# Scores on column halves of the array and inner products on row halves, 64 tokens at a time, in a gated recurrence

## The chip, the cores and the metric

The kernel runs on one core of one Trainium2 chip. The metric is the device time of one execution in microseconds (us). Before the change the median of three runs is 2944.78 us (2944.32 to 2950.28).

## The reference

One layer of a hybrid backbone is computed in float32 for 128 context tokens and 1024 latent tokens (1152 together) of width 1024. The layer normalises, projects to all its branches at once, runs grouped attention and a two-direction gated recurrence side by side, merges them, projects back, and then runs a convolutional feed-forward part.

The recurrence has 8 heads with keys and values 128 wide, and two directions. It walks over chunks of 64 tokens:

```python
def step(S, inp):
    qc, kc, vc, gc = inp
    b = jnp.cumsum(gc, axis=2)
    b_last = b[:, :, -1:, :]
    q_dec = qc * jnp.exp(b)
    k_dec = kc * jnp.exp(-b)
    scores = jnp.einsum("bhtk,bhsk->bhts", q_dec, k_dec) * causal
    o = jnp.einsum("bhts,bhsv->bhtv", scores, vc) + jnp.einsum("bhtk,bhkv->bhtv", q_dec, S)
    S_new = jnp.exp(b_last[:, :, 0, :])[..., None] * S + jnp.einsum("bhsk,bhsv->bhkv", kc * jnp.exp(b_last - b), vc)
    return S_new, o
```

The outputs of the two directions are added, normalised over the head's 128 values and gated. The context tokens start from zero states in both directions; the latent tokens start from given states.

## The kernel before, in words

The kernel is written out by hand in phases, each with one instruction stream per engine and counted semaphores between them. `phase1` (lines 345 to 815) holds the recurrence. It keeps channels on the 128 partitions and tokens along the free axis, in 9 tiles of 128 tokens (index `j`, `NT` = 9), that is 18 chunks of 64 (`NCH`).

Each head needs six projections of the normalised input ("units": `U_RQ`, `U_RFF`, `U_RFB`, `U_RI`, `U_ZR`, `U_RG`). A unit is three column groups of 384 tokens (`g`), each summed over 8 input blocks with three matmuls per block (`three_pass`, lines 331 to 333: high and low parts of both operands, declared float32r). `unit_part` issues a third of a group: 9, 9 and 6 matmuls.

TensorE's order sets the order of everything here. While the projections of head `r + 1` run, the recurrence of head `r` is put between their thirds: transposes in unit `U_RQ`, the chunk states (`chunk_states`, line 541) in `U_RFF`, and scores and outputs in `U_RFB` (lines 595 to 603): `scores(r, 0)` ahead of the first third, then after each third `scores(r, j + 1)` and `outputs(r, j)`. After `U_RFB`, `sum_squares` (line 579) stands between the first thirds of `U_RI`. This loop runs for 7 heads; the eighth (lines 612 to 623) has no projections left and runs the same steps back to back.

- `scores(r, j)`, line 556: for each direction `d` one float32 matmul of the tile's 128 decayed keys with its 128 decayed queries into the bank `aps`. The scores between the two chunks of a tile are computed too, and set to zero by the mask.
- `mask_scores`, line 784, on VectorE: one multiply of the 256 columns of both directions with the mask `M2`, into `AM`. The mask is loaded by one DMA of SyncE's queue (line 413), ahead of the loads of states and weights.
- `outputs(r, j)`: line 567 multiplies the tile's values with the masked scores, once for each direction; line 571 multiplies each chunk's incoming state `S` with its 64 decayed queries, for two directions and two chunks. All six sum into one bank of `tps` (`tps[:, j % 2, 0:P]`).
- `out_evacuate`, lines 646 and 647, on ScalarE: the tile is copied to `OT`, and its squares to `SQ`. Then `sum_squares` adds the squares over the partitions into `kvps`, and `norm_root` takes the roots.

A float32 matmul of the code is two weight loads and two matmuls in the trace; a transpose or a float32r matmul is one of each. Matmuls whose operands start at partition 64, or whose outputs do, work on a part of the array: `chunk_states` uses the upper and the lower 64 rows by turns (64 tokens of a chunk each, into two different banks), and the conditioning of phase 0 (line 230) uses four groups of 32 columns.

Of the kernel before, what the change touches and what calls it, by code (L numbers as in the profile page):

```python
# [8 lines left out]
ALU = mybir.AluOpType  # L9
ACT = mybir.ActivationFunctionType  # L10
# [4 lines left out]
P = 128  # L15
# [4 lines left out]
NT = T // P  # L20
# [324 lines left out]
def phase1(nc, a, sem, W, w_in64, HH, HL, ident, ones, lb, lb1, lb1n, rgain, w_in, rec_dram, out_state):  # L345

    with ExitStack() as ctx:
        def sb(name, shape, dt=F32):
            return ctx.enter_context(nc.sbuf_tensor(name, shape, dt))
# [11 lines left out]
        OT = sb("rec_out", [P, T])  # L361
        GB = sb("log_f", [P, 2, T])
        BB = sb("cum_log_f", [P, T])
        AM = sb("masked_scores", [P, 2, 2 * P])
        M2 = sb("causal2", [P, 2 * P])
        EL = sb("chunk_decay", [P, 2, NCH])
        MK = sb("chunk_start", [P, T], BF16)
        EPSB = sb("eps_r", [P, 1])
# [2 lines left out]
        SQ = KD[:, 0]  # L371

        proj = pb("proj_ps", [P, 2, 512])
        tps = pb("t_o_ps", [P, 2, 512])
        kvps = pb("kv_ps", [P, 2, 512])
        aps = pb("scores_ps", [P, 2, 512])

        raw_in = [sem("r_raw_in0"), sem("r_raw_in1")]
# [31 lines left out]
        with nc.Block() as block:  # L410
            @block.sync
            def _(sp):
                sp.dma_start(M2[:, :], a["c_mask"]).then_inc(m_in, 16)

                def load(h, u):
                    sp.wait_ge(w_split, h * NU + (u - 2 + 1 + C_SPLIT))
                    sp.dma_start(WR[:, u % 2], w_in[h + UNITS[u]]).then_inc(raw_in[u % 2], 16)

                def load_next_phase(u):
                    sp.wait_ge(w_split, RH * NU + (u - 2 + 1 + C_SPLIT))  # L420
                    load_qkv(sp, WR, w_in, w_in64, 0, u, raw_in[u % 2])

                def first_states(r):
                    sp.dma_start(S[:, 0, 2, :], a["state_hgrn"][0, 0, 0][r]).then_inc(s0_in, 16)
                    sp.dma_start(S[:, 1, NCH - 1, :], a["state_hgrn"][0, 0, 1][r]).then_inc(s0_in, 16)

                def store_states(r):
                    for d in range(2):
                        sp.wait_ge(st[d], r * 17 + 17)
                        sp.dma_start(out_state[0, 0, d][r], S[:, d, NCH, :]).then_inc(st_store, 16)  # L430

                def store_rec(r):
                    sp.wait_ge(rec_ready, r * NG + NG + 1)
                    sp.dma_start(rec_dram[r], OT[:, :]).then_inc(rec_store, 16)

                def window(r, last):
                    if last:
                        ahead = [lambda u=u: load_next_phase(u) for u in range(3)]
                    else:
                        ahead = [lambda u=u: load(r + 2, u) for u in range(4)]  # L440
                    load(r + 1, 4)
                    load(r + 1, 5)
                    store_states(r)
                    ahead[0]()
                    sp.wait_ge(o_done, r * NT + NT + 1)
                    first_states(r + 1)
                    ahead[1]()
                    store_rec(r)
                    for go in ahead[2:]:
                        go()  # L450

                first_states(0)
                for u in range(3, NU):
                    load(0, u)
                for u in range(4):
                    load(1, u)
                with sp.Fori(0, RH - 2) as r:
                    window(r, False)
                window(RH - 2, True)
                store_states(RH - 1)  # L460
                store_rec(RH - 1)
                sp.wait_ge(rec_store, 16 * RH + 1)
                sp.wait_ge(st_store, 32 * RH + 1)
# [28 lines left out]
            def _(pe):  # L492
# [52 lines left out]
                def scores(r, j):  # L545
                    if j == 0:
                        for d in range(2):
                            pe.wait_ge(st[d], r * 17 + links(d, NT - 2))
                    if j == 1:
                        for s in st:  # L550
                            pe.wait_ge(s, r * 17 + 17)
                    if j >= 2:
                        pe.wait_ge(a_out, r * NT + j - 1)
                    cols = slice(j * P, (j + 1) * P)
                    for d in range(2):
                        m = nc.tensor.matmul(aps[:, (j + 1) % 2, d * P:(d + 1) * P], KD[:, d, cols], QD[:, d, cols], start=True, stop=True)
                    m.then_inc(a_done, 1)

                def outputs(r, j):
                    if j == 0:  # L560
                        pe.wait_ge(s0_in, r * 32 + 32)
                    pe.wait_ge(a_out, r * NT + j + 1)
                    if j >= 2:
                        pe.wait_ge(o_out, r * 2 * NT + 2 * (j - 1))
                    o = tps[:, j % 2, 0:P]
                    for d in range(2):
                        nc.tensor.matmul(o, TK[:, j, 2, :], AM[:, j % 2, d * P:(d + 1) * P], start=(d == 0), stop=False)
                    for d in range(2):
                        for h in range(2):
                            c = 2 * j + h  # L570
                            m = nc.tensor.matmul(o[:, h * CH:(h + 1) * CH], S[:, d, c, :], QD[:, d, c * CH:(c + 1) * CH],
                                                 start=False, stop=(d == 1 and h == 1))
                    m.then_inc(o_done, 1)

                def sum_squares(r, g):
                    pe.wait_ge(o_out, r * 2 * NT + 6 * (g + 1))
                    if g == 2:
                        pe.wait_ge(ss_out, r * NG + 1)
                    nc.tensor.matmul(kvps[:, g % 2, 0:G], ones[:, :], SQ[:, g * G:(g + 1) * G], start=True, stop=True).then_inc(ss_done, 1)
# [46 lines left out]
            def _(act):  # L626
# [15 lines left out]
                def out_evacuate(r, j):  # L642
                    if j == 0:
                        act.wait_ge(rec_store, r * 16 + 1)
                    act.wait_ge(o_done, r * NT + j + 2)
                    nc.scalar.activation(OT[:, j * P:(j + 1) * P], tps[:, j % 2, 0:P], ACT.Copy).then_inc(o_out, 1)
                    nc.scalar.activation(SQ[:, j * P:(j + 1) * P], tps[:, j % 2, 0:P], ACT.Square).then_inc(o_out, 1)

                def norm_root(r, g):
                    act.wait_ge(ss_done, r * NG + g + 2)  # L650
# [73 lines left out]
            def _(dve):  # L724
# [54 lines left out]
                def mask_scores(r):  # L779
                    for j in range(NT):  # L780
                        dve.wait_ge(a_done, r * NT + j + 1)
                        if j >= 2:
                            dve.wait_ge(o_done, r * NT + j)
                        nc.vector.tensor_tensor(AM[:, j % 2, :], aps[:, (j + 1) % 2, 0:2 * P], M2[:, :], ALU.mult).then_inc(a_out, 1)

                def gate_product(r):
                    dve.wait_ge(zr_sig, r + 1)
# [11 lines left out]
                        nc.vector.tensor_tensor(OT[:, cols], OT[:, cols], RG[:, cols], ALU.mult).then_inc(rec_ready, 1)  # L799

                gates(0)
                dve.wait_ge(m_in, 16)
                with dve.Fori(0, RH - 1) as r:
                    keys_values(r)
                    chain_states(r)
# [996 lines left out]
```

## Time and profile before

| | before |
|---|---|
| median of 3 runs | 2944.78 us |
| the profiled execution | 2944.99 us |
| its span, first to last instruction | 2943.0 us |
| mean granted TensorE clock | 0.966 |
| TensorE matmuls busy | 2692.6 us (91%) |
| TensorE weight loads busy | 2437.3 us (83%) |
| VectorE busy | 1761.9 us (60%) |
| ScalarE busy | 1073.2 us (36%) |
| GpSimd busy | 514.6 us (17%) |

The profile is of one execution. PE is TensorE's matmul row and PEld its weight loads, DVE is VectorE, ACT ScalarE, POOL GpSimd; SPq is SyncE's queue. A row of the timeline gives the start of the first of its instructions, the time from there to the end of the last, the line, the tile written and the tiles read, the shape of the weights (rows\*columns) and of the moving operand, and the count. Matmuls are pipelined, so the busy times of neighbours overlap: what one costs is the distance between starts. A matmul's row may begin while its weights are still loading.

### The profile page before, as it was taken

The numbers are of one execution on the slowest core, as the hardware profiler recorded it, in microseconds if no ns is written. First come the engines' busy times: TensorE is split into PE (matmuls) and PEld (weight loads), VectorE is DVE, ScalarE is ACT, GpSimd is POOL, SyncE is SP. The second block draws the span as 40 slices with busy tenths as digits, with TensorE's granted clock in tenths as the row PEclk, the third lists the DMA queues.
The fourth block names the chain that finished last, engine by engine and source line by source line (L and its number), as shares of the span: only waits on it lengthen the run. The fifth ranks groups of instructions, "written<-read, shape, count | busy, mean of one in ns | idle before, by whom it ended". The sixth has DMA issues, their size and how long they took to land. (4 is left out here: it accounts for less than half of the span.)

```text
span 2943.0 us, 42964 instructions
## 1 busy us (share of the span) xinstructions
PE 2692.6 (91%) x15167; PEld 2437.3 (83%) x15167; DVE 1761.9 (60%) x2674; ACT 1073.2 (36%) x1855; POOL 514.6 (17%) x288
## 2 busy tenths in 40 slices
PE   5899999999997989989889989496899999999997
PEld 2799999999996866856866866395899999999996
DVE  3234535434454687688688678413466677766676
ACT  3223223322322267267357357502322222222223
POOL 0222112212211100010010010021222222222220
PEclk9999999999998999999999999698899999999998
DMA  9311111111111000200200200410111111111101
GB/s 371 100 38 40 39 30 45 40 32 45 38 40 34 20 4 0 63 7 0 63 7 0 63 0 0 172 39 8 58 40 39 43 43 43 43 36 43 43 29 71
DMA packets 164341, 137.55 MB, mean 47 GB/s; under 512 B 18092, under 2 KB 141516, under 8 KB 164300
## 3 DMA queue, kind: packets, MB, share of 16 engines
q1 hardware_dynamic: 163084, 132.29, 14.2%
q10 hardware_dynamic: 1216, 4.72, 0.4%
q8 instruction: 26, 0.43, 0.1%
q14 instruction: 15, 0.12, 0.0%
HBM read 121.52 MB, written 15.47 MB: 47 GB/s over the span
## 5 line engine op out<-in xcount | busy, mean ns | idle before, releaser
L331 PE MATMUL proj_ps<-act_hi,w_hi 128*128 128x384 f32 x1152 | 407.9, 354 | 5.0 <-ACTq L627 5.0
L1694 DVE SCALAR_TENSOR_TENSOR resid_t<-down_ps,mod,resid_t 128x128 f32<-128x128 f32 x704 | 301.5, 509 | 151.9 <-PE down_ps L333 151.8
L331 PE MATMUL up_ps<-act_hi,w_hi 128*128 128x384 f32 x1056 | 360.2, 341 | 34.9 <-ACTq L1637 33.0
L332 PE MATMUL proj_ps<-act_lo,w_hi 128*128 128x384 f32 x1152 | 387.8, 337 | 0.0
L333 PE MATMUL proj_ps<-act_hi,w_lo 128*128 128x384 f32 x1152 | 387.6, 337 | 0.0
L332 PE MATMUL up_ps<-act_lo,w_hi 128*128 128x384 f32 x1056 | 359.8, 341 | 0.0
L333 PE MATMUL up_ps<-act_hi,w_lo 128*128 128x384 f32 x1056 | 359.7, 341 | 0.0
L1301 DVE TENSOR_TENSOR probs_lo<-probs,probs_hi 128x512 fp32r<-128x512 f32 x324 | 233.4, 743 | 71.1 <-ACT probs_hi L1178 61.1
L1672 DVE SCALAR_TENSOR_TENSOR conv<-up,conv_t,conv 128x127 f32<-128x127 f32 (+1 forms) x176 | 217.9, 1297 | 94.8 <-ACT conv L1648 94.8
L1175 ACT ACTIVATE probs<-att_ps 128x512 f32<-128x512 f32 x324 | 195.6, 604 | 132.0 <-PE att_ps L1069 66.7
L1288 DVE TENSOR_REDUCE row_max<-att_ps 128x1 f32<-128x1280 f32 (+1 forms) x144 | 195.1, 1355 | 63.3 <-PE att_ps L1052 61.6
L331 PEld LDWEIGHTS proj_ps<-act_hi,w_hi 128*128 128x128 f32 x1152 | 217.4, 189 | 14.6 <-POOLq L467 5.1
L331 PEld LDWEIGHTS up_ps<-act_hi,w_hi 128*128 128x128 f32 x1056 | 199.5, 189 | 35.8 <-POOLq L1578 33.6
L332 PEld LDWEIGHTS proj_ps<-act_lo,w_hi 128*128 128x128 f32 x1152 | 217.6, 189 | 2.8
L333 PEld LDWEIGHTS proj_ps<-act_hi,w_lo 128*128 128x128 f32 x1152 | 217.0, 188 | 0.0
L332 PEld LDWEIGHTS up_ps<-act_lo,w_hi 128*128 128x128 f32 x1056 | 199.5, 189 | 0.0
L333 PEld LDWEIGHTS up_ps<-act_hi,w_lo 128*128 128x128 f32 x1056 | 199.5, 189 | 0.0
L1178 ACT ACTIVATE probs_hi<-att_ps 128x512 fp32r<-128x512 f32 x324 | 195.2, 602 | 0.0
L331 PE MATMUL down_ps<-gated_hi,w_hi 128*128 128x384 f32 x528 | 177.1, 335 | 10.6 <-DVE gated_lo L1684 10.6
L1591 POOL CAST w_hi<-w_raw 128x1024 fp32r<-128x1024 f32 x64 | 68.2, 1065 | 649.5 <-PE up_ps L333 436.0
L1654 ACT ACTIVATE gated_hi<-gated 128x1152 fp32r<-128x1152 f32 x22 | 25.7, 1167 | 416.9 <-DVE gated L1680 416.9
L332 PE MATMUL down_ps<-gated_lo,w_hi 128*128 128x384 f32 x528 | 177.0, 335 | 0.0
(236 smaller groups left out, 5623.2 us busy)
## 6 DMA issues: line engine op xcount, KB each, us to landing
w_raw<-in_w_in SPq DMA_DIRECT2D x64, 512.0 KB, 3.9
ada_w<-in_ada_w SPq DMA_DIRECT2D x12, 2048.0 KB, 14.4
w_raw<-in_w_up SPq DMA_DIRECT2D x44, 512.0 KB, 3.9
w_raw<-in_w_down SPq DMA_DIRECT2D x22, 512.0 KB, 3.4
rec_scratch<-rec_out SPq DMA_DIRECT2D x8, 576.0 KB, 2.8
za_gate<-rec_scratch SPq DMA_DIRECT2D x8, 576.0 KB, 4.1
mix_scratch<-attn_t SPq DMA_DIRECT2D x8, 576.0 KB, 2.8
mix_in<-mix_scratch SPq DMA_DIRECT2D x8, 576.0 KB, 4.2
```

The source lines that it names most:

```text
L331: nc.tensor.matmul(out, w_hi, x_hi, start=(k == 0), stop=False)
L332: nc.tensor.matmul(out, w_hi, x_lo, start=False, stop=False)
L333: return nc.tensor.matmul(out, w_lo, x_hi, start=False, stop=last)
L1175: nc.scalar.activation(PE32[:, slot(n, i), :], ps[:, B_ST + slot(n, i), :], ACT.Exp, scale=HEAD ** -0.5)
L1178: nc.scalar.activation(PH[:, split_slot(n, i), :], ps[:, B_ST + slot(n, i), :], ACT.Exp, scale=HEAD ** -0.5).then_inc(ex_done, 1)
L1288: nc.vector.tensor_reduce(M4[:, h:h + 1], s, AX_X, ALU.max).then_inc(m_done, 1)
L1301: nc.vector.tensor_tensor(PL[:, s, :], PE32[:, slot(n, i), :], PH[:, s, :].bitcast(F32), ALU.subtract).then_inc(lo_done, 1)
L1591: nc.gpsimd.tensor_copy(WH[:, s], WR[s]).then_inc(w_hi, 1)
L1654: nc.scalar.activation(GH[:, :], GF[:, :], ACT.Copy).then_inc(gh_ok, 1)
L1672: nc.vector.scalar_tensor_tensor(c, U[:, s, t0 + src:t0 + src + w], CW[:, tap, bass.ds(f + s * FB, 1)], c, ALU.mult, ALU.add).then_inc(tap ...
L1694: m = nc.vector.scalar_tensor_tensor(x, dn[:, n % RING, t0 - g * G:t1 - g * G], MOD[:, 40 + j, grp:grp + 1], x, ALU.mult, ALU.add)
```

## The change

Scores are computed for each chunk of 64 tokens alone: a tile has two matmuls in each direction, and the second chunk's output goes to partitions 64 to 127, so that the two chunks use the left and the right 64 columns of the array. The scores, the mask and the masked scores become half as wide (128 columns in place of 256). The inner products take the 64 values and the 64 masked scores of one chunk, so that the two chunks use the upper and the lower 64 rows, and each chunk has an output bank of its own: the banks of `tps` and `kvps` become one tensor of four. The two products with states that are always zero (forward into chunk 0, backward into chunk 1) are left out. The mask is loaded in four DMAs, ScalarE reads its two 64-column halves from two banks, and `sum_squares` waits until all 9 tiles of the head are copied out, since it writes banks that hold outputs now.

```diff
-        AM = sb("masked_scores", [P, 2, 2 * P])
-        M2 = sb("causal2", [P, 2 * P])
+        AM = sb("masked_scores", [P, 2, 2 * CH])
+        M2 = sb("causal2", [P, 2 * CH])
...
-        tps = pb("t_o_ps", [P, 2, 512])
-        kvps = pb("kv_ps", [P, 2, 512])
+        okv = pb("t_o_kv_ps", [P, 4, 512])
+        tps, kvps = okv[:, 0:2], okv[:, 2:4]
...
-                sp.dma_start(M2[:, :], a["c_mask"]).then_inc(m_in, 16)
+                for h in range(2):
+                    for d in range(2):
+                        sp.dma_start(M2[h * CH:(h + 1) * CH, d * CH:(d + 1) * CH],
+                                     a["c_mask"][h * CH:(h + 1) * CH, d * P + h * CH:d * P + (h + 1) * CH]).then_inc(m_in, 16)
...
-                    cols = slice(j * P, (j + 1) * P)
                     for d in range(2):
-                        m = nc.tensor.matmul(aps[:, (j + 1) % 2, d * P:(d + 1) * P], KD[:, d, cols], QD[:, d, cols], start=True, stop=True)
+                        for h in range(2):
+                            cols = slice((2 * j + h) * CH, (2 * j + h + 1) * CH)
+                            m = nc.tensor.matmul(aps[h * CH:(h + 1) * CH, (j + 1) % 2, d * CH:(d + 1) * CH], KD[:, d, cols], QD[:, d, cols],
+                                                 start=True, stop=True)
...
-                    o = tps[:, j % 2, 0:P]
+
+                    o = [okv[:, 2 * (j % 2) + h, 0:CH] for h in range(2)]
                     for d in range(2):
-                        nc.tensor.matmul(o, TK[:, j, 2, :], AM[:, j % 2, d * P:(d + 1) * P], start=(d == 0), stop=False)
+                        for h in range(2):
+                            rows = slice(h * CH, (h + 1) * CH)
+                            nc.tensor.matmul(o[h], TK[rows, j, 2, :], AM[rows, j % 2, d * CH:(d + 1) * CH], start=(d == 0), stop=False)
                     for d in range(2):
                         for h in range(2):
                             c = 2 * j + h
-                            m = nc.tensor.matmul(o[:, h * CH:(h + 1) * CH], S[:, d, c, :], QD[:, d, c * CH:(c + 1) * CH],
-                                                 start=False, stop=(d == 1 and h == 1))
+                            if (d, c) in ((0, 0), (1, 1)):
+                                continue
+                            m = nc.tensor.matmul(o[h], S[:, d, c, :], QD[:, d, c * CH:(c + 1) * CH],
+                                                 start=False, stop=(d == (0 if c == 1 else 1)))
...
                 def sum_squares(r, g):
-                    pe.wait_ge(o_out, r * 2 * NT + 6 * (g + 1))
+                    pe.wait_ge(o_out, r * 2 * NT + 2 * NT)
...
-                    nc.scalar.activation(OT[:, j * P:(j + 1) * P], tps[:, j % 2, 0:P], ACT.Copy).then_inc(o_out, 1)
-                    nc.scalar.activation(SQ[:, j * P:(j + 1) * P], tps[:, j % 2, 0:P], ACT.Square).then_inc(o_out, 1)
+                    o = okv[:, 2 * (j % 2):2 * (j % 2) + 2, 0:CH]
+                    cols = slice(j * P, (j + 1) * P)
+                    nc.scalar.activation(OT[:, cols].rearrange("p (h c) -> p h c", h=2), o, ACT.Copy).then_inc(o_out, 1)
+                    nc.scalar.activation(SQ[:, cols].rearrange("p (h c) -> p h c", h=2), o, ACT.Square).then_inc(o_out, 1)
...
-                        nc.vector.tensor_tensor(AM[:, j % 2, :], aps[:, (j + 1) % 2, 0:2 * P], M2[:, :], ALU.mult).then_inc(a_out, 1)
+                        nc.vector.tensor_tensor(AM[:, j % 2, :], aps[:, (j + 1) % 2, 0:2 * CH], M2[:, :], ALU.mult).then_inc(a_out, 1)
...
-                dve.wait_ge(m_in, 16)
+                dve.wait_ge(m_in, 64)
```

## Rows read from the trace of the kernel before

**Rows 1.** Windows (PE, PEld, DVE, ACT, POOL; PEclk; DMA): one head; its stage.

```profile
381.40:484.80 103.40, 103.40 (x682) 99.16 (x681) 46.40 (x69) 29.70 (x55) 22.87 (x13) 1.00 0.13 39
...
413.16:441.84 28.68, 28.68 (x219) 28.67 (x218) 5.95 (x13) 5.04 (x19) 4.04 (x3) 1.00 0.08 23
```

**Rows 2.** Timeline of PE (start, us, line, op, out<-in, shapes, count), one tile.

```profile
415.11 0.34 PE L333 MATMUL proj_ps<-act_hi,w_lo 128*128 128x384 f32 x1
415.29 0.61 PE L556 MATMUL scores_ps<-q_dec,k_dec 128*128 128x128 f32 x4
416.17 1.00 PE L571 MATMUL t_o_ps<-q_dec,states 128*128 128x64 f32 x8
```

**Rows 3.** Timeline of PEld for the same tile.

```profile
416.06 0.97 PEld L571 LDWEIGHTS t_o_ps<-q_dec,states 128*128 128x128 f32 x8
416.96 0.19 PEld L331 LDWEIGHTS proj_ps<-act_hi,w_hi 128*128 128x128 f32 x1
417.07 0.19 PEld L332 LDWEIGHTS proj_ps<-act_lo,w_hi 128*128 128x128 f32 x1
```

**Rows 4.** Timeline of PEld and PE around chunk_states, on row halves.

```profile
408.23 0.18 PEld L541 LDWEIGHTS kv_ps<-keys_values_t 64*128 64x128 f32 x1 [0.25 <-issue]
408.34 0.19 PEld L541 LDWEIGHTS kv_ps<-keys_values_t 64*128 64x128 f32 x1
408.88 0.19 PEld L331 LDWEIGHTS proj_ps<-act_hi,w_hi 128*128 128x128 f32 x1
...
407.96 0.34 PE L333 MATMUL proj_ps<-act_hi,w_lo 128*128 128x384 f32 x1
408.68 0.27 PE L541 MATMUL scores_ps<-keys_values_t 64*128 64x128 f32 x1
```

**Rows 5.** Phase 0, groups of 32 columns: out of them (PE, PEld), into them.

```profile
66.38 1.04 PE L230 MATMUL ada_ps<-ada_w,cond_silu 128*32 128x512 f32 x8
66.81 0.61 PE L230 MATMUL ada_ps<-ada_w,cond_silu 128*32 128x512 f32 x4
67.35 0.19 PEld L240 LDWEIGHTS vps<-row_select,mod_rows 128*128 128x128 f32 x1 [0.84 <-issue]
85.12 0.49 PE L248 MATMUL x_ps<-ident,x 128*128 128x128 f32 x3
85.54 0.16 PEld L230 LDWEIGHTS ada_ps<-ada_w,cond_silu 128*32 128x32 f32 x8 [0.17 <-issue]
```

**Rows 6.** Phase 2: weights of 64 columns (L1078) between weights of 128, float32r.

```profile
1302.86 0.14 PEld L1078 LDWEIGHTS att_ps<-probs_hi,values_lo 128*64 128x64 f32 x1
1303.09 0.40 PE L1078 MATMUL att_ps<-probs_hi,values_lo 128*64 128x512 f32 x1
1303.33 0.39 PE L1079 MATMUL att_ps<-probs_lo,values_hi 128*128 128x512 f32 x1
```

**Rows 7.** Timeline of PEld, the first scores of a head, behind row halves.

```profile
413.17 0.52 PEld L556 LDWEIGHTS scores_ps<-q_dec,k_dec 128*128 128x128 f32 x4
413.72 0.19 PEld L332 LDWEIGHTS proj_ps<-act_lo,w_hi 128*128 128x128 f32 x1
```

**Rows 8.** The last outputs of a head, its copies, the first sum of squares.

```profile
440.50 0.61 PE L567 MATMUL t_o_ps<-masked_scores,keys_values_t 128*128 128x128 f32 x4
442.15 0.27 ACT L647 ACTIVATE k_dec<-t_o_ps 128x128 f32<-128x128 f32 x1
443.40 0.81 PE L579 MATMUL kv_ps<-k_dec,ones 128*128 128x384 f32 x2
```

**Rows 9.** The mask on DVE; ACT at the end; SPq, POOL at the start.

```profile
419.27 0.42 DVE L784 TENSOR_TENSOR masked_scores<-scores_ps,causal 128x256 f32<-128x256 f32 x1 [2.92 <-PE scores_ps L556]
925.64 1.28 ACT L651 ACT_TABLE_LOAD   x1
93.70 0.35 SPq L413 DMA_DIRECT2D causal<-in_c_mask  x1
108.59 1.04 POOL L476 CAST w_hi<-w_raw 128x1024 fp32r<-128x1024 f32 x1 [17.97 <-PE proj_ps L333]
```

## The prediction

> **What bounds the kernel now.** I read the page's slices first, then the windows of one head. In phase 1 TensorE does not stop: in one head of the loop it is busy 103.40 of 103.40 us, and in that head's stage of scores and outputs 28.68 of 28.68, at a granted clock of 1.00, while VectorE needs 5.95 us of that stage and ScalarE 5.04 [rows 1]. The reader is to see that whatever a tile takes on TensorE is paid in full, and that nothing saved on the other two engines counts.
>
> Next the timeline of one tile, by distances between starts. Scores, inner products and products with states stand between 415.29 and 417.07, where the weights of the next projection are in and its second load can begin [rows 2, 3]. That is 1.78 us for 4 + 4 + 8 passes, 0.111 each. The eight passes over states move 64 columns, the others 128, and yet cost the same: their weight loads follow each other from 416.06 to 416.96, 0.112 each [rows 3]. So a load of 128 weight columns sets that price. A pass that streams 64 columns needs only 0.054: four groups of columns stream 512 each in 66.81 - 66.38 = 0.43, and an eighth of that is 0.054 [rows 5].
>
> **Part by part.**
>
> Scores. Four passes over the whole array (0.44) become eight in four pairs, each with 64 weight columns and 64 moving ones. A load of 64 columns has no float32 row of its own. The row of 64 columns is 0.05 shorter than one of 128 (0.14 against 0.19) [rows 3, 6], so I take 0.055, half of 0.111; the ends are 0 and 0.11. The two of a pair should run side by side, as the four column groups of phase 0 do, whose eight passes come at 0.43 for four [rows 5], and as the row halves of chunk_states, whose eight passes fit between 408.23 and 408.68 + 0.11, four steps of 0.11 behind a first load [rows 4]. With a few ns between loads a pair costs 0.057, and all four 0.23. If the pairs do not overlap it is 0.46.
>
> Inner products. Four passes at 0.111 become eight in four pairs on row halves. Each pair still loads 128 weight columns, and in chunk_states such loads stand 0.11 apart [rows 4]. So 0.44 before and 0.44 after: halving the rows and the moving columns buys nothing, since the load sets the price.
>
> Products with states: unchanged at 0.89, but tile 0 has four passes fewer: 4 x 0.111 = 0.45 less for each head.
>
> Changes of shape. Now the array goes from whole to column halves, to row halves and back, in every tile. Rows show what that costs. Into row halves: the last pass of the projection starts at 407.96 and streams 0.17 (the distance from 415.11 to 415.29), to 408.13; the first load stands only at 408.23, where otherwise it is hidden under the pass before [rows 2, 4]. So 0.10 of nothing, and then the load itself in the open. Out of them: 408.68 + 0.11 = 408.79, next load at 408.88, 0.09 [rows 4]. No semaphore is waited for there. Out of column groups: 66.81 + 0.02 for the last of the four + 0.43 = 67.26, next load at 67.35, again 0.09. Into them: the third transpose starts at 85.12 + 2 x 0.11 = 85.34, streams until 85.45, load at 85.54, 0.09, though that one may also have waited for data [rows 5]. Against this stand the weights of 64 columns in phase 2: loaded 0.23 ahead of their pass, while another one runs, with the next pass 0.24 behind and no gap [rows 6]. They use the left half alone and are float32r; the scores use both halves and are plain float32, as in phase 0. So I take a stop of 0.10 at each of the three changes, with the first load behind it uncovered. The ends are none (rows 6) and 0.15.
>
> The Trainium skill, TensorEngine Tiling (Array Packing), Key Properties, says that a change of tiling mode drains the engine. By that rule there are three stops in a tile, as in the sum below; by the phase 2 rows alone there would be two. The Trainium skill, PSUM — Partial Sum Buffer, The four PSUM rules, adds that float32r matmuls force the mask of all column groups, which would take those rows out of the comparison; no run here shows that yet.
>
> The sum for a tile in the loop:
> - stop into column halves 0.10, first load 0.06, four pairs 0.23
> - stop into row halves 0.10, four loads 0.44, the last pair's streaming 0.06
> - stop back to the whole array 0.10, eight loads 0.89, the projection's load 0.11
>
> That is 2.09 against 1.78, or 0.31 more. Tiles 0 to 7 of 8 heads: 64 x 0.31 = 19.8. The last tile of a head has no scores behind it: now 440.50 to 441.84 (12 passes), 1.34 [rows 1, 8]; then 0.10 + 0.44 + 0.06 + 0.10 + 0.89 + 0.11 = 1.70, so 8 x 0.36 = 2.9. The zero states: 8 x -0.45 = -3.6. The first scores of a head follow row halves and already pay a stop: from 413.17 to 413.72 now [rows 7], 0.55; then 0.06 + 0.23 + 0.10 + 0.11 = 0.50, so -0.4. In the last head, where scores follow states and not a projection, a tile grows by 0.26 and not 0.31: -0.4. Sum: **+18.3 us**. The profiled execution took 2944.99, 0.2 above the median; 2944.99 + 18.3 = 2963.3, and I say 2963.
>
> Waits. The first sum of squares now waits for all 18 copies of its head. Behind it on TensorE stand the rest of `U_RI` and all that follows, and ScalarE waits for it with the roots. The last copy ends at 442.15 + 0.27 = 442.42, and the sum's first pass starts at 443.40, behind a third of a projection [rows 8]: 0.98 in hand, and the change moves both alike. In the last head nothing stands between, so the sum starts up to 0.7 later; but ScalarE loads a table from 925.64 to 926.92 before it can take a root [rows 9], which covers a sum of about 1.0 us that begins at 925.7. Cost 0, at most 0.5.
>
> Other engines. ScalarE's copies read two banks in one instruction, a shape the trace lacks; the nearest row took 0.27 [rows 8], and with 5.04 of 28.68 us busy [rows 1] even twice as long hides. VectorE's mask multiply halves its columns from 0.42; VectorE waits 2.92 before it, and TensorE reads the result a tile later [rows 9]: nothing, either way. Three more mask loads on SyncE's queue at 0.35 each put the states and weights about 1.1 later; the first weight split behind them begins at 108.59 and waits for TensorE, about 14 us after these issues [rows 9]. Nothing.
>
> **The rivals.**
>
> *Column halves change without a stop.* If they behave as the weights of 64 columns in phase 2 [rows 6], the entry costs nothing in the 64 tiles (0.16 each, 10.2) and the exit behind the first scores neither (8 x 0.15 = 1.2). Then +7 us: 2952. For it: those rows. Against: the gap behind the column groups [rows 5].
>
> *Changing shape is free when work is queued (the faster side).* The gaps of rows 4 and 5 would belong to something else there, and the weights would come in early as everywhere else. A tile costs 0.23 + 0.44 + 0.89 = 1.56, 0.22 less: 72 x -0.22 - 3.6 = -19.4, or 2925.5. Its place is the three borders in a tile. It decides where a border costs below about 0.09, since a tile then saves 0.22 and the zero states another 0.05, to be shared by three. I measured about 0.16 (stop and uncovered load), so it is unlikely.
>
> *The two halves of the scores do not overlap.* Then the change does not do what it says for the scores: 0.46 in place of 0.23, 72 x 0.23 = 16.6 on top, 2980. For it: no row has plain 64-column pairs. Against: four column groups together [rows 5].
>
> **How the numbers follow.** Three stops (2963): 0.65, with a range of its own of 2957 to 2970, a stop being uncertain by 0.03 (72 x 3 x 0.03 = 6.5). Column halves without a stop (2952): 0.16. Free changes (2925.5) or a part of them: 0.11. Scores without overlap (2980): 0.08. The range reaches from below the second case to the upper end of the first and a little beyond: 2949 to 2973; the last two cases stay out. A measurement of this kernel can tell 0.2%, 5.9 us, from no change. Slower by more: the first and last case and most of the second, 0.84. Within: a part of the second, and stops half as dear, 0.07. Faster: 0.09.
>
> **What the profile would show.** One head of the loop longer by about 2.3 us, all in its stage of scores and outputs (28.7 to about 31). In a tile, three idle times of weight loads in front of the lines for scores, inner products and states. Pairs of scores 0.06 apart, pairs of inner products 0.11, states 0.11. States with 544 passes in place of 576. No new wait in front of the sum of squares. I am wrong if weights of the inner products appear during the scores' passes (no stop), if the right half's pass starts when the left's is over, or if time is lost outside of this stage.

## The result and the profile after

The changed kernel took 2967.88 us in the median of six runs (2961.46 to 2978.61) beside 2945.28 for the kernel before: a ratio of 1.0079, 95% interval 1.0055 to 1.0103. 2963 was predicted, in a range of 2949 to 2973. The six times lie in two groups: three from 2961.5 to 2963.2 and three from 2972.5 to 2978.6. The profiled execution belongs to the second.

| | before | after |
|---|---|---|
| the profiled execution | 2944.99 us | 2978.61 us |
| its span | 2943.0 us | 2976.6 us |
| mean granted TensorE clock | 0.966 | 0.960 |
| TensorE matmuls busy | 2692.6 us | 2725.1 us |
| VectorE busy | 1761.9 us | 1753.0 us |
| ScalarE busy | 1073.2 us | 1073.4 us |

First the windows of one head of the loop and of its stage of scores and outputs, as in [rows 1] (PE, PEld, DVE, ACT, POOL; PEclk; DMA):

```profile
388.10:493.70 105.60, 105.60 (x751) 97.89 (x750) 45.19 (x69) 29.70 (x55) 22.99 (x13) 1.00 0.12 38
420.00:450.74 30.74, 30.74 (x287) 27.27 (x285) 4.75 (x13) 5.04 (x19) 4.28 (x4) 1.00 0.07 21
```

The stage went from 28.68 to 30.74 us, 2.06 more. A whole head of the loop, from its first scores to those of the next, went from 103.53 to 105.60: what a head lost it lost in this stage. PE still shows no idle time, but PEld, busy all through this stage in the kernel before (28.67 of 28.68), now stands still for 3.5 us. A row of the matmul timeline runs from start to modelled end, and hides that.

One tile, in the timelines of PE and of PEld, as in [rows 2, 3]:

```profile
425.06 0.34 PE L333 MATMUL proj_ps<-act_hi,w_lo 128*128 128x384 f32 x1
425.33 0.45 PE L560 MATMUL scores_ps<-q_dec,k_dec 128*64 128x64 f32 x8
425.71 0.66 PE L575 MATMUL t_o_kv_ps<-masked_scores,keys_values_t 64*128 64x64 f32 x8
426.30 1.10 PE L581 MATMUL t_o_kv_ps<-q_dec,states 128*128 128x64 f32 x8
```

```profile
425.32 0.31 PEld L560 LDWEIGHTS scores_ps<-q_dec,k_dec 128*64 128x64 f32 x8 [0.25 <-issue]
425.71 0.52 PEld L575 LDWEIGHTS t_o_kv_ps<-masked_scores,keys_values_t 64*128 64x128 f32 x8
426.30 0.97 PEld L581 LDWEIGHTS t_o_kv_ps<-q_dec,states 128*128 128x128 f32 x8
427.30 0.19 PEld L332 LDWEIGHTS proj_ps<-act_lo,w_hi 128*128 128x128 f32 x1
```

The projection's last pass starts at 425.06, streams 0.17, and is over at 425.23; the first load of the scores stands at 425.32. That is the stop, 0.09 us. From 425.23 to the projection's second load at 427.30 are 2.07 us, against 1.78 before. From scores to inner products are 0.39, which the prediction's terms give as 0.06 load + 0.23 pairs + 0.10 stop; from inner products to states are 0.59, as 0.44 loads + 0.06 streaming + 0.09 stop.

In the loop the sum of squares, which has the new wait, starts at its place, 0.18 behind the projection's last pass:

```profile
452.13 0.34 PE L333 MATMUL proj_ps<-act_hi,w_lo 128*128 128x384 f32 x1
452.31 0.81 PE L589 MATMUL t_o_kv_ps<-k_dec,ones 128*128 128x384 f32 x2
```

In the last head it has to wait: TensorE stands still for 0.54 us, until ScalarE has copied the last tile.

```profile
959.27 4.21 PE L589 MATMUL t_o_kv_ps<-k_dec,ones 128*128 128x384 f32 x6 [0.54 <-ACT k_dec L659]
```

Seven heads at 2.07 are 14.5 us; the two spans differ by 33.6. Most of the rest stands in the last head. Its windows before (transposes and chunk states, then first scores to last product with states), and after (the transposes and chunk states in three pieces):

```profile
895.38:908.10 12.72, 9.25 (x101) 7.71 (x99) 10.33 (x35) 5.28 (x8) 3.39 (x2) 1.00 0.00 0
908.10:924.86 16.76, 16.25 (x144) 16.09 (x144) 5.95 (x13) 3.57 (x16) 0.00 (x0) 1.00 0.04 10
```

```profile
912.56:918.00 5.44, 4.28 (x44) 3.84 (x42) 3.10 (x8) 4.61 (x8) 3.39 (x2) 1.00 0.01 3
918.00:921.00 3.00, 1.96 (x20) 1.67 (x22) 3.00 (x12) 0.68 (x1) 0.00 (x0) 0.91 0.00 0
921.00:926.73 5.73, 5.13 (x39) 4.24 (x36) 4.41 (x17) 0.00 (x0) 0.00 (x0) 0.50 0.00 0
926.73:958.32 31.59, 31.02 (x214) 27.93 (x212) 4.75 (x13) 3.56 (x16) 0.00 (x0) 0.50 0.02 5
```

PEclk is the column to read. In the chunk states, whose instructions the change does not touch, the granted clock fell from 1.00 to 0.50 (1.2 GHz), and it stayed there through all nine tiles: 31.59 us in place of 16.76, and 1.4 us more in the chunk states (14.17 against 12.72). So the 33.6 us are 14.5 in the loop, 14.8 + 1.4 in the last head, and 2.7 from later first transposes of phase 1 (177.52 against 174.83). In the fourteen profiles of this study that start lies anywhere between 174.2 and 178.5. The three more loads of the mask are not what delays it:

```profile
95.14 2.80 SPq L415 DMA_DIRECT2D causal<-in_c_mask  x4
111.29 1.04 POOL L479 CAST w_hi<-w_raw 128x1024 fp32r<-128x1024 f32 x1 [19.22 <-PE proj_ps L333]
```

The four loads took 2.80 us in place of 0.35 [rows 9], more than the 1.1 us that the prediction added for them, but the first weight split still waits for TensorE, and from it to the first transposes are 66.2 us in both kernels. TensorE itself begins its projections 1.6 us later (95.95 against 94.35), with more passes at half clock.

### The profile page after: what moved, and what is told of

Its sections match the earlier page's. It is cut to its first block and busy times, and to the rows that moved or that the text cites. A ratio compares the mean times of both kernels' runs of the same rounds, so it can differ in the third digit from the quotient of the medians.

```text
span 2976.6 us, 44055 instructions
## 1 busy us (share of the span) xinstructions
PE 2725.1 (92%) x15711; PEld 2442.4 (82%) x15711; DVE 1753.0 (59%) x2674; ACT 1073.4 (36%) x1855; POOL 515.4 (17%) x288
## 3 DMA queue, kind: packets, MB, share of 16 engines
q1 hardware_dynamic: 163260, 132.22, 14.1%
## 5 line engine op out<-in xcount | busy, mean ns | idle before, releaser
L331 PEld LDWEIGHTS up_ps<-act_hi,w_hi 128*128 128x128 f32 x1056 | 199.2, 189 | 35.6 <-POOLq L1590 33.6
L333 PE MATMUL down_ps<-gated_hi,w_lo 128*128 128x384 f32 x528 | 177.2, 336 | 0.0
```

The lines of the kernel that those rows point to most:

```text
L331: nc.tensor.matmul(out, w_hi, x_hi, start=(k == 0), stop=False)
L333: return nc.tensor.matmul(out, w_lo, x_hi, start=False, stop=last)
```

## The experiments

Two questions were open: whether each border of shapes costs what the sum says, column halves too, and what the half clock in the last head hangs on. Loop times are one head from its first scores to the next head's; "the last head" is the stretch from its first scores to its last product with states. The kernel before takes 103.53 (413.17 in [rows 7] to 516.70) and 16.76. A time is the median of a kernel's executions, and behind it stands the ratio to the kernel before, with its 95% interval. The first and the last row of a head's view serve for their starts alone: such a row ends where the view ended, so that its count is cut. The code is shown in excerpts.

**The zero products alone.** The kernel before, without the four passes.

```diff
+                            if (d, c) in ((0, 0), (1, 1)):
+                                continue
...
```

> The kernel before with one part of the change: the two products with zero states left out, nothing else. Theory (on the loop a pass over 128 weight columns costs 0.111 us of TensorE, which never stops): 4 passes x 8 heads x 0.111 = 3.6 us less, a ratio of 0.9988; tile 0 of a head 1.33 us instead of 1.78, all other tiles 1.78. Rival (the pass is hidden behind something, or the scores of the next tile come too early and wait for the mask): no change, ratio 1.000.

One head, in the timeline of PEld (the first scores of two heads):

```profile
412.80 0.19 PEld L556 LDWEIGHTS scores_ps<-q_dec,k_dec 128*128 128x128 f32 x1
515.88 0.19 PEld L556 LDWEIGHTS scores_ps<-q_dec,k_dec 128*128 128x128 f32 x1
```

The head takes 103.08, which is 0.45 less: four passes at 0.111, as expected. The time of 2944.03 us (0.9998, 0.9985 to 1.0011) doesn't separate -3.6 us from none; the trace does. This run also shows the half clock in the last head of a kernel with whole-array tiles. Two windows there, ahead of the return and behind it:

```profile
906.92:910.50 3.58, 3.54 (x17) 3.27 (x16) 1.80 (x5) 0.00 (x0) 0.00 (x0) 0.50 0.15 41
911.00:924.60 13.60, 13.60 (x123) 13.60 (x124) 4.24 (x8) 3.56 (x16) 0.00 (x0) 1.00 0.00 1
```

The clock fell in the chunk states here too, but was back within two tiles. The last head took 17.68.

**Scores on column halves alone.** The zero products stay in, so the 3.6 us that the expectation takes off do not apply: the theory's sum is +9.2 and rival 1's -14.1.

```diff
...
-                        m = nc.tensor.matmul(aps[:, (j + 1) % 2, d * P:(d + 1) * P], KD[:, d, cols], QD[:, d, cols], start=True, stop=True)
+                        for h in range(2):
+                            cols = slice((2 * j + h) * CH, (2 * j + h + 1) * CH)
+                            m = nc.tensor.matmul(aps[h * CH:(h + 1) * CH, (j + 1) % 2, d * P + h * CH:d * P + (h + 1) * CH],
+                                                 KD[:, d, cols], QD[:, d, cols], start=True, stop=True)
```

> The kernel before with the scores on column halves (and the zero products left out); inner products stay on the whole array, so a tile has two changes of shape and not three. Theory (a change of shape into or out of column halves costs a stop of 0.10 us and the first load in the open): tile 0.10 + 0.06 + 0.23 + 0.10 + 0.11 + 12 x 0.111 = 1.93 us against 1.78, so 64 x 0.15 - 0.4 - 3.6 = +5.6 us, about 2951. Rival 1 (only row halves stop the array, column halves change freely, as the 64-column weights of phase 2 suggest): tile 1.56, 64 x -0.22 - 3.6 = -17.7 us, about 2927.5. Rival 2 (one of the two borders is free): a tile of about 1.77, -4 us.

It took 2964.39 us, 1.0059 (1.0038 to 1.0079). The timeline of PEld: first scores of two heads, and between them one tile.

```profile
417.02 0.14 PEld L557 LDWEIGHTS scores_ps<-q_dec,k_dec 128*64 128x64 f32 x2
...
419.16 0.31 PEld L557 LDWEIGHTS scores_ps<-q_dec,k_dec 128*64 128x64 f32 x8 [0.25 <-issue]
419.54 0.52 PEld L569 LDWEIGHTS t_o_ps<-masked_scores,keys_values_t 128*128 128x128 f32 x4
419.98 0.97 PEld L573 LDWEIGHTS t_o_ps<-q_dec,states 128*128 128x128 f32 x8
420.99 0.19 PEld L332 LDWEIGHTS proj_ps<-act_lo,w_hi 128*128 128x128 f32 x1
...
521.65 0.14 PEld L557 LDWEIGHTS scores_ps<-q_dec,k_dec 128*64 128x64 f32 x2
```

The pass ahead of these scores ends at 419.07, so the tile takes 1.92 to 420.99 (1.93 in the theory): a stop into the column halves and one out of them, and none between inner products and states, both on the whole array (0.44 = 4 x 0.11). A head takes 104.63, +1.10; the theory has 8 x 0.15 - 0.05 = 1.15. Column halves are not free, and the rival with the phase 2 rows falls. Eight heads of this are 9 us; the rest of the time is the last head, 30.39 us at a clock of 0.52. Its windows (chunk states, last head):

```profile
904.75:917.47 12.72, 9.25 (x101) 7.71 (x99) 10.33 (x35) 5.28 (x8) 3.39 (x2) 1.00 0.01 1
917.47:947.86 30.39, 29.62 (x181) 27.75 (x180) 5.95 (x13) 3.56 (x16) 0.00 (x0) 0.52 0.02 5
```

Here the clock held through the chunk states and fell behind the first scores, right after a wait of 0.77 us for the last states. Of the nine runs, three at a mean clock of 0.966 or 0.967 lie at 2952 to 2955, where the sum without the clock ends.

**Inner products on row halves alone.** Scores whole, zero products in; the wait of the sum of squares as in the change.

```diff
+                        for h in range(2):
+                            rows = slice(h * CH, (h + 1) * CH)
+                            nc.tensor.matmul(o[h], TK[rows, j, 2, :], AM[rows, j % 2, d * P + h * CH:d * P + (h + 1) * CH], start=(d == 0), stop=False)
...
```

> The kernel before with the inner products on row halves alone (two output banks, and the later wait of the sum of squares, as in the change); scores on the whole array, zero products kept. Theory (each border of the row halves costs a stop of 0.10 us and the first load in the open): tile 0.44 + 0.10 + 0.44 + 0.06 + 0.10 + 0.89 + 0.11 = 2.14 us against 1.78, 72 x 0.36 = +25.9 us, about 2971: more than the whole change costs, since the whole change shares a border between column and row halves and saves in the scores. Rival 1 (the column halves or the new wait before the sum of squares are what costs, not the rows): tile 1.78, no change, 2945. Rival 2 (the clock of TensorE in the last head is what costs): tile 1.78 in the loop, and up to 15 us in the last head alone.

It took 2978.98 us, 1.0105 (1.0078 to 1.0131). PEld, one tile between the first scores of two heads:

```profile
422.96 0.19 PEld L556 LDWEIGHTS scores_ps<-q_dec,k_dec 128*128 128x128 f32 x1
...
425.61 0.52 PEld L569 LDWEIGHTS t_o_kv_ps<-masked_scores,keys_values_t 64*128 64x128 f32 x8
426.20 0.97 PEld L573 LDWEIGHTS t_o_kv_ps<-q_dec,states 128*128 128x128 f32 x8
427.20 0.19 PEld L332 LDWEIGHTS proj_ps<-act_lo,w_hi 128*128 128x128 f32 x1
...
529.56 0.19 PEld L556 LDWEIGHTS scores_ps<-q_dec,k_dec 128*128 128x128 f32 x1
```

The scores start at 425.07, so the tile takes 2.13 to 427.20 (2.14 in the theory). 0.59 between inner products and states, as in the changed kernel: 0.15 of it is stop and streaming that the same four loads don't have on the whole array. A head takes 106.60, +3.07 for 3.24. So half of the change costs more than the whole, as expected. Its six times are 2968.8 to 2972.4 (clock 0.965 to 0.968) and 2985.5 to 2986.9 (0.958 to 0.961); the profile is one of the latter, with 35.27 us in the last head. The clock is thus a second cost, but not the rival's: the loop alone has 21.5 us.

**The last head, taken apart.** Three kernels beside the changed one on the same chip: changed shapes in the loop only, changed shapes in the last head only, and the changed kernel with extra matmuls where TensorE waits for the states. For the second and third a flag, set apart for the loop and the last head, chooses the shapes:

```diff
-                        scores(r, j + 1)
-                    outputs(r, j)
+                        scores(r, j + 1, LAST_WHOLE)
+                    outputs(r, j, LAST_WHOLE)
...
```

> The changed kernel once more, beside the three below on the same chip. Theory (the loop's 7 heads cost 2.07 us each, 14.5 in all; in the last head 1.6 us at full clock, and up to 14.8 where the clock falls in the chunk states and stays at half): times between 2961 and 2978, depending on the clock of the last head. Rival (the spread has nothing to do with the last head): the same spread, but the last head always alike.

> Changed shapes in the 7 heads of the loop, shapes of the kernel before in the last head. Theory (stops of 0.10 us with their loads in the open, three a tile): each head 105.60 us, 7 x 2.07 = +14.5 us over the kernel before, about 2959.5; and the last head from its first scores to its last states 16.8 us as before, or 17.7 where the clock falls in the chunk states and comes back, as in the run with the zero products left out. Rival (in the changed kernel it is the time behind the loop that costs, whatever the shapes of the last head): about 30 us there, and +28 in all.

> Shapes of the kernel before in the loop, changed shapes in the last head alone. Theory (tiles with stops in them do not bring the clock back once the chunk states have lost it): each loop head 103.53 us; from the last head's first scores to its last states 18.3 us where the clock held, some 31 where it fell: +1.6 to +15 us, a median between, 2947 to 2960. Rival (the half clock comes from seven heads of changed shapes before, not from the last head's own): 18.3 us in any run, +1.6 us, 2946.8.

```diff
                 for j in range(NT):
                     chunk_states(r, j)
+                    if j == 0:
+                        pe.wait_ge(proj_out, r * PG + (PG + C_OUT))
+                    for _ in range(5 if j == 1 else 2 if j > 1 else 0):
+                        nc.tensor.matmul(proj[:, 0, 0:G], HH[:, 1, 0:P], HH[:, 0, 0:G], start=True, stop=True)
                 scores(r, 0)
```

> The changed kernel with extra work in the last head: behind the chunk states of tile 1 five, behind those of tiles 2 to 8 two matmuls each of 384 columns into a bank that nobody reads, 0.17 us each, put where TensorE waits for VectorE's states. Theory (the clock falls because the array stands idle there, and the tiles with stops do not bring it back): granted clock 1.00 through the last head, its scores to its last states 18.3 us, and a median near the lowest of the changed kernel, 2961 to 2964. Rival 1 (the clock falls for another reason): 31 us in the last head and a median of about 2968 or, with the extra work in the way, above. Rival 2 (the extra matmuls delay the states): up to 1 us for each of 8 tiles.

| kernel | median us | ratio to before, interval | a loop head | last head, clock |
|---|---|---|---|---|
| changed, again | 2975.67 | 1.0103 (1.0086 to 1.0120) | 105.60 | 31.60, 0.50 |
| changed in the loop only | 2959.04 | 1.0054 (1.0038 to 1.0070) | 105.60 | 16.76, 1.00 |
| changed in the last head only | 2958.72 | 1.0049 (1.0036 to 1.0063) | 103.53 | 31.58, 0.50 |
| changed, extra matmuls | 2960.07 | 1.0049 (1.0035 to 1.0063) | 105.60 | 17.75, 1.00 |

Windows of the transposes with chunk states and of the last head: first of the kernel with changed shapes in the last head only, then of the one with extra matmuls.

```profile
894.79:908.95 14.16, 11.38 (x101) 9.75 (x99) 10.51 (x35) 5.28 (x8) 3.40 (x2) 0.78 0.00 0
908.95:940.53 31.58, 31.02 (x213) 27.91 (x212) 7.41 (x22) 3.57 (x16) 0.00 (x0) 0.50 0.02 5
```

```profile
911.39:925.62 14.23, 13.65 (x120) 10.41 (x118) 11.20 (x37) 5.29 (x8) 3.39 (x2) 1.00 0.00 1
925.62:943.37 17.75, 17.49 (x213) 15.69 (x212) 4.35 (x12) 3.56 (x16) 0.00 (x0) 1.00 0.03 9
```

The loop alone costs 12.5 us in the medians (14.5 by its heads), the last head alone 12.2 where its shapes at full clock cost 1.0 (17.75 against 16.76). All six executions with changed shapes in the last head alone have a mean clock of 0.960 to 0.963, all six with changed shapes in the loop alone one of 0.965 to 0.970. So it is the last head's own shapes that hold the clock down, not seven changed heads ahead of them. With TensorE kept at work in the chunk states PEclk is 1.00 throughout, and the same tiles need 17.75. That kernel's six times are 2957.3 to 2963.1, the changed one's four 2973.8 to 2976.6: extra work of 19 matmuls, which delays the states by 1.5 us (14.23 against 12.72), wins 15.6 us against the changed kernel on this chip. The theory holds, both rivals of the clock fall; that the states are delayed is true, at 1.5 and not 8 us.

**Extra work inside the tiles.**

```diff
                     outputs(r, j)
...
+                    for _ in range(4 if j < NT - 1 else 0):
+                        nc.tensor.matmul(proj[:, 0, 0:G], HH[:, 1, 0:P], HH[:, 0, 0:G], start=True, stop=True)
```

> The changed kernel with extra work in the tiles of the last head, not in its chunk states: behind the outputs of tiles 0 to 7 four matmuls of 384 columns each into a bank that nobody reads (8 x 4 x 0.17 = 5.5 us at full clock). Theory (after the clock has fallen, tiles that spend part of their time on stops and short passes do not bring it back, while busier ones do): where the clock falls in the chunk states, it returns within the last head, and the scores to the last states take some 18 + 5.5 us and a few more for the stretch at half; the median lies below the changed kernel's of the same chip in spite of the extra work, or within 5 us of it. Rival (once lost, the clock does not return in the last head whatever the tiles do; what counts is the chunk states alone): 31.6 + 11 = 42 us there, and 11 us above the changed kernel's slow times, 2985.

It took 2988.48 us, 1.0126 (1.0106 to 1.0146). The windows of the chunk states and the last head:

```profile
913.30:927.25 13.95, 11.54 (x100) 9.53 (x98) 10.68 (x35) 5.28 (x8) 3.39 (x2) 0.79 0.00 1
927.25:969.94 42.69, 42.12 (x246) 36.46 (x244) 4.75 (x13) 3.57 (x16) 0.00 (x0) 0.50 0.01 4
```

The rival is right: 42.69 for 42, at half clock to the end, and four of the five times are 2984.3 to 2990.0. The fifth, 2970.6 at a mean clock of 0.967, has no trace. That these extra matmuls in the tiles bring the clock back is false.

**One unbroken row of extra work.**

```diff
                 scores(r, 0)
...
+                for _ in range(24):
+                    nc.tensor.matmul(proj[:, 0, 0:G], HH[:, 1, 0:P], HH[:, 0, 0:G], start=True, stop=True)
```

> The changed kernel with one unbroken row of extra work in the last head: 24 matmuls of 384 columns into a bank that nobody reads, behind the first scores and ahead of all outputs (24 x 0.173 = 4.2 us at full clock, 8.3 at half). The extra work inside the tiles, with stops between its portions, did not bring the clock back; whole-array tiles did, in the run with the zero products left out, 2 us after TensorE's last idle time. Theory (a row of passes on the whole array without a stop brings the clock back, whatever stands behind it may keep it): where the clock fell in the chunk states it is 1.00 again before the row ends, the last head's scores to last states take 18 + 4 to 7 us, and no run is above 2970; median 2964 to 2968. Rival 1 (once lost it does not return in the last head of the changed kernel): 31.6 + 8.3 = 40 us, slow runs near 2984. Rival 2 (it returns in the row and is lost again in the tiles with stops): between, 2970 to 2980.

It took 2965.07 us, 1.0066 (1.0052 to 1.0079), with all five times between 2964.2 and 2967.1. The windows: chunk states, first scores with the row, the rest.

```profile
911.80:924.53 12.73, 9.26 (x101) 7.71 (x99) 10.33 (x35) 5.29 (x8) 3.40 (x2) 1.00 0.01 1
924.53:929.27 4.74, 4.74 (x33) 4.42 (x32) 1.15 (x4) 0.00 (x0) 0.00 (x0) 1.00 0.10 28
929.27:946.32 17.05, 17.05 (x205) 15.35 (x204) 3.60 (x9) 3.58 (x16) 0.00 (x0) 1.00 0.01 2
```

No time is above 2970, as the theory says, and both rivals fall. But in the profiled execution the clock had not fallen ahead of the row, so a return within it is not shown; it may be that the row keeps the clock up, since it also fills the wait behind the first scores. The tiles with stops behind it stand at 1.00 to the end: entered at full clock, they held it here.

**Three tiles of scores at once.** One stop in and one out for three tiles; inner products whole, with the masked scores in diagonal blocks of a matrix zeroed once; zero products left out.

```diff
-                def scores(r, j):
+                def scores(r, g):
...
+                    for i in range(3):
+                        for d in range(2):
+                            for h in range(2):
+                                cols = slice((6 * g + 2 * i + h) * CH, (6 * g + 2 * i + h + 1) * CH)
+                                m = nc.tensor.matmul(aps[h * CH:(h + 1) * CH, (g + 1) % 2, i * P + d * CH:i * P + (d + 1) * CH],
+                                                     KD[:, d, cols], QD[:, d, cols], start=True, stop=True)
+                        m.then_inc(a_done, 1)
...
+                        dve.wait_ge(a_done, r * NT + 3 * (j // 3 + 1))
...
```

> A candidate that keeps the gain of the column halves and pays fewer borders: the scores of three tiles at once on column halves, inner products on the whole array with the masked scores of a tile in diagonal blocks (the other blocks zeroed once), zero products left out. Theory (a border costs a stop and an uncovered load whatever stands on either side, and pairs cost 0.057): three tiles of scores 0.10 + 0.06 + 12 x 0.057 + 0.10 + 0.11 = 1.06 us against 12 x 0.111 = 1.33; the first group of a head, behind row halves, 0.47 less; 8 x (2 x 0.27 + 0.47) + 3.6 = 11.7 us less, about 2933.5, ratio 0.996. Rival (the mask, two instructions for a tile now and after the whole group, comes too late for the outputs): TensorE waits in front of the outputs in each group, and the time is that of the kernel before or above it.

It took 2933.13 us, 0.9963 (0.9949 to 0.9978): 12 us less for the 11.7 worked out. PEld, a group between the first scores of two heads:

```profile
411.85 0.14 PEld L558 LDWEIGHTS scores_ps<-q_dec,k_dec 128*64 128x64 f32 x2
...
419.29 0.78 PEld L558 LDWEIGHTS scores_ps<-q_dec,k_dec 128*64 128x64 f32 x24 [0.25 <-issue]
420.14 0.52 PEld L570 LDWEIGHTS t_o_ps<-masked_scores,keys_values_t 128*128 128x128 f32 x4
...
513.87 0.14 PEld L558 LDWEIGHTS scores_ps<-q_dec,k_dec 128*64 128x64 f32 x2
```

The pass ahead ends at 419.19: 0.10 stop, then 0.85 for 24 passes with their first load and the stop out, and with the inner products' first load 1.06, to the hundredth. A head takes 102.02, 1.51 less. The mask does not come late, and the last head takes 15.23 at full clock. This version is faster than both kernels. Eleven of the twelve times are 2929.7 to 2935.8, one is 2949.7 at a mean clock of 0.961.

**The extra matmuls in this kernel and in the one before**, at the same place as above, 12 in the one and 19 in the other.

> The candidate with the scores of three tiles at once, and in its last head extra matmuls behind the chunk states (five behind tile 1, one behind each of tiles 2 to 8). Theory (the candidate loses the clock only in some executions, one of 12 at 2949.7 against 2930 to 2936 for the others): no time above 2940, the median within 2 us of the candidate's 2933.1. Rival (the extra matmuls delay the states more than the clock is worth): 2 to 4 us above.

> The kernel before with the same extra matmuls in its last head (five, then two behind each of seven tiles). Theory (in the kernel before, tiles on the whole array win the clock back within some 10 us where it falls, so little is lost): the extra work costs the states 1.5 us and saves at most 2, so no change: 2944 to 2947. Rival (the kernel before also loses 10 us and more in many executions): 2935 to 2938.

The first took 2935.17 us, 0.9955 (0.9942 to 0.9968), four times from 2929.5 to 2936.8. That is no gain over the kernel without them; whether they prevent the rare slower execution, four are too few to tell. The second took 2945.77, 0.9995 (0.9982 to 1.0008): no change, as expected. The kernel before has nothing measurable to win there.

## Why the prediction was right, and what it missed

The likeliest case came in: slower, within the range, and the stops cost what was forecast for them. That the median of the whole lies in the range is in part luck. It stands between executions with a mean clock of 0.966 to 0.968 and others with 0.960 to 0.964, and the loss of the clock in the last head was not foreseen. Of the ten executions of the changed kernel six took more than 2973, the upper end of the range, and the four of the second measurement have their median at 2975.67. Point by point:

- *Three stops a tile.* Stops of 0.09 to 0.10 and the loads behind them in the open; a tile 2.07 for 2.09. The column halves stop as the row halves do. The rival from the phase 2 rows would have given a tile of 1.56 with column halves alone, and that tile took 1.92. The Trainium skill, TensorEngine Tiling (Array Packing), Key Properties, has the rule that a change of mode drains the engine; every border between whole array and halves, or between the two kinds of halves, agrees here, at 0.09 to 0.10 us. The Trainium skill, PSUM — Partial Sum Buffer, The four PSUM rules, remarks that float32r matmuls force the column mask; that would fit the phase 2 rows having no gap, but no run here tried it by itself.
- *Pairs of scores at 0.057.* 0.70 for twelve pairs in the grouped kernel, 0.058 each: they overlap, and that rival falls.
- *Inner products at 0.111 a pair.* They follow each other at 0.11. Halving rows buys nothing where the load of 128 columns sets the price.
- *Zero products -0.45 a head, no new wait, other engines nothing.* The zero products and the loop are as said; the copies from two banks take 0.28 us, the mask 0.29. In the last head there is a new wait of 0.54 us in front of the sum of squares, at the "at most 0.5" of the text and against the sign "no new wait"; with the extra matmuls, at full clock, the table load covers it, and the first root follows 0.02 us behind that load. The mask's loads cost nothing that the trace shows, though they took longer than said.
- *The sum.* 2.07 a loop head, where the terms give 2.34 (8 x 0.31 + 0.36 - 0.45 - 0.05): 0.02 to 0.03 too much for each tile. In the last head 1.0 at full clock for 1.9 (1.2 in busy time, 17.49 against 16.25; the wait for the last states was shorter with the extra matmuls). Together 15.5 us for 18.3, or 2960.8, where the changed kernel's faster runs (2961.5 to 2963.2) and the one with extra matmuls (2960.1) stand.
- *What it missed.* "Time is lost outside of this stage" was named as what would make it wrong, and that happened: the last head, costed at +1.9 with a clock of 1.00, took 16.2 us more with its chunk states in the profiled execution, some 15 of them by a clock of 0.50. That TensorE is busy for only 9.25 of the 12.72 us of transposes and chunk states there could have been read from the trace of before; the clock of 1.00 behind them was taken as given. Two errors of opposite sign, a sum 2.8 too high and the clock left out, leave the median 5 us above the forecast; the term that failed is the clock of the last head, put at nothing without a reason.

Open: why the clock falls in the chunk states in one execution and not in the next, and what wins it back. Whole-array tiles did within two tiles, in one profile; tiles with two or three stops did not in six profiles, with extra matmuls between them or without, though PE's row shows them 31.02 of 31.59 us busy. The Trainium skill, TensorE: Matmul & The Clock Gate, Part 1, has the clock follow how busy the engine has been; the gap in the chunk states agrees with that, and a half clock through 31 us of a busy row does not, as the profile counts busy.

One return stands in all fourteen profiles: the projections at the start of phase 1 begin at half clock and get back to 1.00 in a row of passes of 384 columns over the whole array, without a stop. In the changed kernel (windows):

```profile
95.95:101.20 5.25, 5.25 (x16) 5.25 (x17) 1.20 (x3) 0.55 (x1) 0.00 (x0) 0.50 0.26 67
101.50:106.50 5.00, 5.00 (x31) 5.00 (x30) 0.00 (x0) 0.49 (x1) 0.00 (x0) 1.00 0.62 164
```

These passes differ from the tiles in their stops, but in type and columns too; which of these counts is not shown.

## What to carry to other kernels

Using half of the array paid here only where the passes of one shape stand together: a border costs 0.10 us and the load behind it, about two passes here, so count the borders before the passes saved, and group (three tiles at once turned +1.1 us a head into -1.5, the latter with the zero products). Price a change at the clock of each place, and look for a stretch where TensorE waits ahead of it: stops that cost 1 us at full clock cost 15 where the clock had fallen, and 19 matmuls put into idle time ahead kept the clock up.

## What the runs showed of the hardware

A change between the whole array and halves of it stops the weight loads for 0.09 to 0.10 us, for columns as for rows, in and out; the 64-column float32r weights of phase 2 show no such gap [rows 6]. The granted clock knows 1.00 and 0.50 here, and a fall to 0.50 outlasted 42.69 us of tiles with stops and extra matmuls between them. The changed last head, entered at 1.00, kept it in two profiles (behind the extra matmuls and with the row); in the kernel with column halves alone it fell right after a wait of 0.77 us behind the first scores.
